# Stick-breaking sums by pairs of heads, as one-pass products of a signed triangle with high and low halves

**Profiler page.** One profiled execution on the slowest core, in us unless ns is written; L12 is line 12 of the kernel. 1 busy time (PEld: TensorE's weight loads), 2 busy tenths in 40 slices (PEclk: granted clock), 3 DMA queues, 4 the chain that ended last, 5 costly groups with the idle time before them and its releaser, 6 DMA issues.

```text
span 930.9 us, 20440 instructions
## 1 busy us (share of the span) xinstructions
PE 915.0 (98%) x8848; PEld 869.1 (93%) x8848; DVE 671.3 (72%) x973; ACT 555.9 (60%) x856; POOL 7.9 (1%) x12
## 2 busy tenths in 40 slices
PE   8999999999999999999999999999999999999997
PEld 7988799999999999878999999999989899989897
DVE  6999667866654679976777666448698679588575
ACT  6964566644433588355764544338587667486575
POOL 0100000000000001000000000000000000000000
PEclk9999999999999999999999999999999999999999
DMA  9541224665555544211466655554544335454232
GB/s 322 206 157 65 64 74 177 239 224 205 198 181 194 180 171 137 98 64 47 145 249 234 257 190 184 200 205 137 180 139 136 127 129 187 153 176 141 93 136 86
DMA packets 24313, 150.94 MB, mean 162 GB/s; under 512 B 2976, under 2 KB 3616, under 8 KB 7200
## 3 DMA queue, kind: packets, MB, share of 16 engines
q1 hardware_dynamic: 24080, 149.37, 45.3%
q10 hardware_dynamic: 144, 0.26, 0.1%
HBM read 147.26 MB, written 1.05 MB: 159 GB/s over the span
## 4 chain that ended last, share of the span: by engine, by line
PE 70%; DVE 19%; ACT 7%; issue 3%; DMA 1%; SPq 1%; DVEq 0%; ACTq 0%
PE bank L1992 9%; PE bank L1990 9%; PE bank L1991 9%; DVE w_lo L277 6%; PE bank L2014 4%; PE bank L2012 4%; PE bank L2013 3%; PE bank L2222 3%; PE bank L2223 3%; PE bank L2224 3%; ACT w_hi L271 2%; PE bank L2261 1%; PE bank L1121 1%; PE bank L2262 1%; PE bank L2263 1%
## 5 line engine op out<-in xcount | busy, mean ns | idle before, releaser
L277 DVE TENSOR_TENSOR w_lo<-w_raw,w_hi 128x1024 fp32r<-128x1024 f32 x256 | 306.1, 1225 | 106.2 <-ACT w_hi L271 105.6
L271 ACT ACTIVATE w_hi<-w_raw 128x1024 fp32r<-128x1024 f32 x256 | 259.5, 1053 | 202.1 <-PE bank L1992 103.6
L1990 PE MATMUL bank<-act_hi,w_hi 128*128 128x256 f32 x704 | 194.5, 276 | 0.0
L1991 PE MATMUL bank<-act_lo,w_hi 128*128 128x256 f32 x704 | 194.3, 276 | 0.0
L1992 PE MATMUL bank<-act_hi,w_lo 128*128 128x256 f32 x704 | 194.3, 276 | 0.0
L1990 PEld LDWEIGHTS bank<-act_hi,w_hi 128*128 128x128 f32 x704 | 132.2, 188 | 0.1
L1991 PEld LDWEIGHTS bank<-act_lo,w_hi 128*128 128x128 f32 x704 | 132.2, 188 | 0.0
L1992 PEld LDWEIGHTS bank<-act_hi,w_lo 128*128 128x128 f32 x704 | 132.2, 188 | 0.0
L2222 PE MATMUL bank<-act_hi,w_hi 128*128 128x256 f32 x352 | 100.0, 284 | 0.8 <-DVE w_lo L277 0.5
L2223 PE MATMUL bank<-act_lo,w_hi 128*128 128x256 f32 x352 | 97.5, 277 | 0.0
L2224 PE MATMUL bank<-act_hi,w_lo 128*128 128x256 f32 x352 | 97.4, 277 | 0.0
(11 more groups left out here) (378 smaller groups left out, 1972.8 us busy)
## 6 DMA issues: line engine op xcount, KB each, us to landing
w_raw<-in_w_ffn SPq DMA_DIRECT2D x66, 1024.0 KB, 4.8
w_raw<-in_w_mix SPq DMA_DIRECT2D x62, 1024.0 KB, 4.9
small_w<-in_small SPq DMA_DIRECT2D x2, 1280.0 KB, 7.7
w_raw<-in_w_mix SPq DMA_DIRECT2D x8, 256.0 KB, 6.5
x_res<-in_x_channels SPq DMA_DIRECT2D x4, 256.0 KB, 6.0
probs<-in_w_mix SPq DMA_DIRECT2D x2, 512.0 KB, 7.8
probsT<-in_w_mix SPq DMA_DIRECT2D x1, 1024.0 KB, 10.1
mem<-in_mem_channels SPq DMA_DIRECT2D x1, 1024.0 KB, 7.3
```

Source lines behind the costliest of these rows:

```text
L271: self.nc.scalar.activation(hi, self.piece(self.raw_slot(g), p), ACT.Copy).then_inc(self.hi_ready, 1)
L277: self.nc.vector.tensor_tensor(lo, self.piece(self.raw_slot(g), p), hi.bitcast(fp32), ALU.subtract).then_inc(self.lo_ready, 1)
L1990: TE.matmul(o, hi[:, w], HI[:, k, :], start=(k == 0 and x == 0), stop=False)
L1991: TE.matmul(o, hi[:, w], LO[:, k, :], start=False, stop=False)
```

**Timings so far.**

| what | before |
| --- | --- |
| time, median of 3 runs (lowest, highest) | 933.3 us (931.84, 933.4) |
| the profiled execution's own time, and its span | 932.74 us, 930.9 us |
| TensorE busy | 915.0 us (98%) |
| VectorE busy | 671.3 us (72%) |
| ScalarE busy | 555.9 us (60%) |
| granted TensorE clock, mean | 0.999 |
| TensorE busy from 635 to 900 us (both second mixing blocks) | 263.19 of 265 us |
| first layer: first sums, turn, second group's later scores start | 710.38, 719.99, 728.06 us |
| second layer: the same | 852.40, 861.56, 869.62 us |
| masking by the signed mask (VectorE, L2340) | 4 times, 1358 ns each |

**Reference program.**

```python
z = jnp.einsum('bhqd,bhkd->bhqk', qb, kb) * scale
past = jnp.arange(q1)[None, :] < jnp.arange(q0, q1)[:, None]
log_beta = jax.nn.log_sigmoid(z)
log_one_minus = jnp.where(past, log_beta - z, 0.0)
later = lax.cumsum(log_one_minus, axis=3, reverse=True) - log_one_minus
w = jnp.where(past, jnp.exp(log_beta + later), 0.0)
outs.append(jnp.einsum('bhqk,bhkd->bhqd', w, vb))
```

**Modification.** The signed mask is gone: the masked scores carry a large negative bias, and the sign moves into the triangle and the full matrix. Both are rounded by ScalarE to the one-pass type, and each softplus is split into a high half (ScalarE) and a low half (VectorE, into memory of the memory attention's inputs, which is free after chunk 11). The sums are made for a pair of heads with eight products of 256 columns, in two banks. All sums now stand behind chunk 11 and the first part of chunk 12: one pair, the turn, one pair, the products with the values, the first scores of the second group, one pair. The absolute values are taken by ScalarE for three heads at a time from the masked scores. The arguments are formed for each pair with two operations. In ScalarE's list the first two weights go behind the second half of chunk 12 and the values of chunk 11.

```diff
-    put("sbneg", np.where(past, -1.0, 0.0))
-    put("trisb", row >= col)
+    put("trisb", np.where(row >= col, -1.0, 0.0))
+    put("allsb", np.full((P, P), -1.0))
...
-    LM = K.sb("sb_lom", [P, 6, 384], c=c)
+    LM = K.sb("sb_lom", [P, 6, 384], f32r, c=c)
+    REST = [x.rearrange("p k t -> p (k t)")[:, at_:at_ + 768].rearrange("p (h n) -> p h n", h=2)
+            for x, at_ in ((MLO, 0), (MLO, 768), (MHI, 0))]
+    SIGNS = K.sb("sb_signs", [P, 2, P], f32r, c=c)
...
-    def stick_sums(pe, h):
-        pe.wait_ge(*at("sb_lom", 1 + h // 3))
-        if h < 2:
-            pe.wait_ge(*at("sb_abs", 6))
+    def stick_sums(pe, i):
+        if i == 0:
+            pe.wait_ge(*at("sb_abs", 1))
             pe.wait_ge(*at("sb_zm", 6))
         else:
-            pe.wait_ge(*at("sb_arg", h - 1))
-        o = banks[4 + h % 2]
-        TE.matmul(o[:, 0:T], cst("trisb"), LM[:, h, 0:T], start=True, stop=False)
-        TE.matmul(o[:, P:T], cst("ones"), LM[:, h, T:384], start=False, stop=True)
-        TE.matmul(o[:, T:384], cst("trisb"), LM[:, h, T:384], start=True, stop=True).then_inc(*up("sb_sum"))
+            pe.wait_ge(*at("sb_arg", 2 * i))
+        pe.wait_ge(*at("sb_lom", 3 + i))
+        tri, full = SIGNS[:, 0, :], SIGNS[:, 1, :]
+        near, far = two(banks[4][:, :]), two(banks[5][:, 0:T])
+        for e in range(2):
+            TE.matmul(near[:, e, :], tri, LM[:, 2 * i + e, 0:T], start=(e == 0), stop=False)
+            TE.matmul(near[:, e, :], tri, REST[i][:, e, 0:T], start=False, stop=False)
+        pair = slice(2 * i, 2 * i + 2)
+        TE.matmul(near[:, :, P:T], full, LM[:, pair, T:384], start=False, stop=False)
+        TE.matmul(near[:, :, P:T], full, REST[i][:, :, T:384], start=False, stop=True)
+        TE.matmul(far[:, :, :], tri, LM[:, pair, T:384], start=True, stop=False)
+        TE.matmul(far[:, :, :], tri, REST[i][:, :, T:384], start=False, stop=True).then_inc(*up("sb_sum"))
...
+    def stick_signs(act):
+        act.wait_ge(sem("second_in"), 16)
+        for i, name in enumerate(("trisb", "allsb")):
+            ins = S.activation(SIGNS[:, i, :], cst(name), ACT.Copy)
+        ins.then_inc(*up("sb_abs"))
+
+    def stick_abs(act, x):
+        act.wait_ge(*at("sb_zm", 3 * x + 3))
+        w = slice(3 * x, 3 * x + 3)
+        S.activation(LL[:, w, :], ZS[:, w, :], ACT.Abs, bias=cst("zero")).then_inc(*up("sb_abs"))
...
+    def stick_hi(act, x):
+        act.wait_ge(*at("sb_lom", x + 1))
+        w = slice(3 * x, 3 * x + 3)
+        S.activation(LM[:, w, :], LL[:, w, :], ACT.Copy).then_inc(*up("sb_l"))
+
     def stick_weights(act, h):
-        act.wait_ge(*at("sb_arg", h + 1))
+        act.wait_ge(*at("sb_arg", h - h % 2 + 2))
...
-        ch(V.scalar_tensor_tensor(LL[:, w, :], ZS[:, w, :], 0.0, LL[:, w, :], ALU.max, ALU.add))
-        ch(V.tensor_tensor(LM[:, w, :], LL[:, w, :], BC("sbneg", 3), ALU.mult), "sb_lom")
...
+        ch.post(V.scalar_tensor_tensor(LL[:, w, :], ZS[:, w, :], 0.0, LL[:, w, :], ALU.max, ALU.add), "sb_lom")
+
+    def stick_lo(dve, ch, i):
+        if i == 0:
+            st.used(dve, Q_MV + 1)
+        dve.wait_ge(*at("sb_l", 4 if i else 2))
+        pair = slice(2 * i, 2 * i + 2)
+        ch.post(V.tensor_tensor(REST[i], LL[:, pair, :], LM[:, pair, :].bitcast(fp32), ALU.subtract), "sb_lom")
+
+    def stick_args(dve, ch, i):
+        dve.wait_ge(*at("sb_sum", i + 1))
+        pair = slice(2 * i, 2 * i + 2)
+        ch.post(V.tensor_tensor(LL[:, pair, 0:T], two(banks[4][:, :]), ZS[:, pair, 0:T], ALU.add), "sb_arg")
+        ch.post(V.tensor_tensor(LL[:, pair, T:384], two(banks[5][:, 0:T]), ZS[:, pair, T:384], ALU.add), "sb_arg")
...
+        proj(pe, 11)
+        proj(pe, 12, (0,))
         stick_sums(pe, 0)
+        soft_turn(pe, 0)
         stick_sums(pe, 1)
-        proj(pe, 11)
-        stick_sums(pe, 2)
-        stick_sums(pe, 3)
-        soft_turn(pe, 0)
-        proj(pe, 12, (0,))
-        stick_sums(pe, 4)
-        stick_sums(pe, 5)
         soft_values(pe, 0)
         soft_scores(pe, 1, 0)
+        stick_sums(pe, 2)
         proj(pe, 12, (1,))
         soft_scores(pe, 1, 1)
...
+        stick_hi(act, 1)
         st.split_hi(act, 11, 0)
         st.split_hi(act, 11, 1)
         soft_exp(act, 0, 0)
         soft_exp(act, 0, 1)
         st.split_hi(act, 12, 0)
+        st.split_hi(act, 12, 1)
+        values_sb(act, 11)
         stick_weights(act, 0)
         stick_weights(act, 1)
-        st.split_hi(act, 12, 1)
-        values_sb(act, 11)
         soft_copy(act, 0)
         stick_weights(act, 2)
         stick_weights(act, 3)
...
-        stick_args(dve, ch, 0)
-        stick_args(dve, ch, 1)
         soft_div(dve, ch, 0, 0)
         st.split_lo(dve, 12, 0)
         soft_div(dve, ch, 0, 1)
+        stick_lo(dve, ch, 0)
+        stick_lo(dve, ch, 1)
         st.split_lo(dve, 12, 1)
+        stick_args(dve, ch, 0)
+        stick_lo(dve, ch, 2)
+        stick_args(dve, ch, 1)
+        st.split_lo(dve, 13, 0)
         stick_args(dve, ch, 2)
-        stick_args(dve, ch, 3)
-        st.split_lo(dve, 13, 0)
-        stick_args(dve, ch, 4)
-        stick_args(dve, ch, 5)
         soft_max(dve, ch, 1, 0)
```

More of the change, by code:

```diff
@@ L90 @@
                    ("rotc", 128), ("dup", 128), ("dil", 384)])
-_columns("second", [("sbneg", 384), ("sbbias", 384), ("trisb", 128), ("cos2", 256), ("sin2", 256)])
+_columns("second", [("sbbias", 384), ("trisb", 128), ("allsb", 128), ("cos2", 256), ("sin2", 256)])
 def constants():
@@ L2184, in stage_mix2 @@
     LL = K.sb("sb_l", [P, 6, 384], c=c)
-    LM = K.sb("sb_lom", [P, 6, 384], c=c)
+    LM = K.sb("sb_lom", [P, 6, 384], f32r, c=c)
+    REST = [x.rearrange("p k t -> p (k t)")[:, at_:at_ + 768].rearrange("p (h n) -> p h n", h=2)
+            for x, at_ in ((MLO, 0), (MLO, 768), (MHI, 0))]
+    SIGNS = K.sb("sb_signs", [P, 2, P], f32r, c=c)
     if layer == 1:
-        after.buffers(*(x.rearrange("p h n -> p (h n)")[:, 0:KT * T] for x in (ZS, LM)))
+        after.buffers(*(x.rearrange("p h n -> p (h n)")[:, 0:KT * T] for x in (ZS, LL)))
     value2 = lambda col, w, s: PV[:, col // 256, s, col % 256:col % 256 + w]
     rows = lambda x: slice(64 * (x % 2), 64 * (x % 2) + 64)
-    BC = lambda name, n: cst(name).rearrange("p (h c) -> p h c", h=1).to_broadcast([P, n, 384])
     def channel_major(q):
@@ L2278, in stick_scores @@
         if h >= 2:
-            pe.wait_ge(*at("sb_abs", h - 1))
             pe.wait_ge(*at("sb_zm", h - 1))
@@ L2309, in stage_mix2 @@
     SB_SCALE = HD ** -0.5
[L2311 to L2314, removed]
+    def stick_signs(act):
[7 more added lines that the diff above has]
+        S.activation(LL[:, w, :], ZS[:, w, :], ACT.Abs, bias=cst("zero")).then_inc(*up("sb_abs"))
     def stick_masked(dve, ch, h):
-        dve.wait_ge(*at("sb_abs", h + 1))
+        dve.wait_ge(*at("sb_s", h + 1))
         ch.post(V.scalar_tensor_tensor(ZS[:, h, :], banks[4 + h % 2][:, 0:384], SB_SCALE, cst("sbbias"),
@@ L2321, in stick_exp @@
     def stick_exp(act, x):
-        act.wait_ge(*at("sb_abs", 3 * x + 3))
+        act.wait_ge(*at("sb_abs", x + 2))
         w = slice(3 * x, 3 * x + 3)
@@ L2329, in stick_log @@
         S.activation(LL[:, w, :], LL[:, w, :], ACT.Ln, bias=cst("one")).then_inc(*up("sb_l"))
+    def stick_hi(act, x):
+        act.wait_ge(*at("sb_lom", x + 1))
+        w = slice(3 * x, 3 * x + 3)
+        S.activation(LM[:, w, :], LL[:, w, :], ACT.Copy).then_inc(*up("sb_l"))
     def stick_weights(act, h):
-        act.wait_ge(*at("sb_arg", h + 1))
+        act.wait_ge(*at("sb_arg", h - h % 2 + 2))
         S.activation(LL[:, h, :], LL[:, h, :], ACT.Exp, bias=cst("zero")).then_inc(*up("sb_w"))
     def stick_softplus(dve, ch, x):
-        dve.wait_ge(*at("sb_l", x + 1))
+        dve.wait_ge(*at("sb_l", 2 * x + 1))
         dve.wait_ge(*at("sb_zm", 3 * x + 3))
         w = slice(3 * x, 3 * x + 3)
-        ch(V.scalar_tensor_tensor(LL[:, w, :], ZS[:, w, :], 0.0, LL[:, w, :], ALU.max, ALU.add))
-        ch(V.tensor_tensor(LM[:, w, :], LL[:, w, :], BC("sbneg", 3), ALU.mult), "sb_lom")
-    def stick_args(dve, ch, h):
-        dve.wait_ge(*at("sb_sum", h + 1))
-        ch.post(V.tensor_tensor(LL[:, h, :], banks[4 + h % 2][:, 0:384], ZS[:, h, :], ALU.add), "sb_arg")
+        ch.post(V.scalar_tensor_tensor(LL[:, w, :], ZS[:, w, :], 0.0, LL[:, w, :], ALU.max, ALU.add), "sb_lom")
[10 more added lines that the diff above has]
+        ch.post(V.tensor_tensor(LL[:, pair, T:384], two(banks[5][:, 0:T]), ZS[:, pair, T:384], ALU.add), "sb_arg")
     CAUSAL, FULL = [P, T], [T, T]
@@ L2621, in _ @@
         st.split_hi(act, 4, 1)
-        stick_abs(act, 0)
-        stick_abs(act, 1)
+        stick_signs(act)
         st.split_hi(act, 5, 0)
@@ L2626, in _ @@
         mem_hi(act, range(0, 4))
-        stick_abs(act, 2)
         st.split_hi(act, 6, 0)
         st.split_hi(act, 6, 1)
-        stick_abs(act, 3)
+        stick_abs(act, 0)
         mem_hi(act, range(4, 8))
@@ L2635, in _ @@
         st.split_hi(act, 7, 1)
-        stick_abs(act, 4)
```

(7 more changed lines are left out.)

**Forecast.** TensorE was taken to bound both second mixing blocks, but its 4.8 us saving to be given back and more through waits: 4.6 + 1.7 - 0.4 = 5.9 us, rounded down to 5.5, so 938.8 us, range 934.5 to 942.

**Effect.** The edit cost 0.78% of the run time.

| what | before | after |
| --- | --- | --- |
| time, median of 6 runs (lowest, highest) | 932.92 us (931.58, 933.4) | 939.7 us (937.39, 942.95) |
| ratio, with 95% interval | | 1.0078 (1.0058 to 1.0098) |
| the profiled execution's own time, and its span | 932.74 us, 930.9 us | 939.3 us, 937.5 us |
| TensorE busy from 635 to 900 us | 263.19 of 265 us | 254.18 of 265 us |
| granted TensorE clock, mean | 0.999 | 0.997 |

The kernel became 6.8 us slower. The two profiled executions differ by 6.6 us in their spans, and by 6.70 us already where the later scores of the second layer start. From the first scores of the first softmax group to the later scores of the second group, the first layer took 25.27 us before and 30.27 us after, the second 24.78 and 26.00 us: 6.2 us of the 6.70 lie in these two stretches of the two second mixing blocks.

A forecast was written before the change was run, and what follows sets the result against it.

The forecast's parts named there:

- Products of a pair cost 0.94 us instead of 1.74, 4.8 us in all: TensorE, both second mixing blocks: eight one-pass products replace a pair's sums, 0.94 against 1.74 us; six pairs save 4.8 us.
- The first sums start at 720.7 us, behind the low half: First layer: VectorE's division ends at 719.8, its low half takes some 0.9 us, so sums run from 720.7 to 721.6.
- The late arguments hold the weights, these the copy of the turned probabilities: First layer, ScalarE: arguments until 723.9, two weights (1.1 us), then the copy (1.64 us), ending at 726.6 instead of 722.2.
- The last arguments hold the weights of the last two heads, these the output copy, this the later scores: First layer: arguments 731.0, weights 4 and 5 732.1, output copy 732.7; later scores started at 728.1, about 4.6 us lost.
- the middle heads' weights and the weight splits: First layer, after the turned probabilities' copy (726.6): weights 2 and 3 and two weight splits, done by 729.8, before last sums.
- The second layer loses 1.7 us: Second layer: TensorE is later relative to VectorE; the same chain ends at about 871.3 against 869.6, 1.7 us lost.
- 0.4 us come back upstream: Upstream: 1.36 us less masking on VectorE returns perhaps 0.4 us of TensorE's short waits.
- The predicted sum: Whole kernel: 4.6 + 1.7 - 0.4 = 5.9 us slower.
- Rounding the sum down from 5.9 to 5.5: Whole kernel: 5.9 us of loss taken as 5.5, since a few queue steps may overlap better.
- The low halves between division and arguments: First layer, VectorE: low half of some 0.9 us after the division; another and a weight split before first arguments (until 723.9).

**Why the prediction was right.**

The main cause: at their new places the sums stand in one chain with work of VectorE and ScalarE that is longer than TensorE's own work there, and ScalarE's two copies stand in its list behind weights that end this chain. TensorE waited 5.7 us in the first layer and 3.2 us in the second of the changed kernel, where it had waited 0.3 us before; 2.8 us of that are waits for weight splits that it now reaches sooner, since the sums no longer stand ahead of them, and 5.8 us are waits for the two copies. That is more than the 4.8 us that the products save. With both copies moved ahead of those weights, and all else as changed, the kernel took 934.6 us instead of 939.7.

The new products at the old places took 932.8 us, as before; the old products at the new places took 935.8 us; both together 939.7 us. The places cost 3.0 us by themselves, and 6.9 us with the new products. Read from the chain, and not shown by runs that separate them, that is because these bring low halves and arguments by pairs into it and take from TensorE the work that would have covered the waits. Waits and savings alone do not make up the sum: from the first group's first scores to the second group's later scores the two layers together lost 6.2 us, while 8.6 us of added waits less 4.8 us are 3.8 us. By estimate another 1.6 us are products at half clock in the first layer (the end of chunk 12's first part and the first sums took 3.2 us in the chain, 1.6 us at the steps of the full clock); 0.8 us were not traced.

- **Products of a pair cost 0.94 us instead of 1.74, 4.8 us in all.** Right where the clock was full: in the second layer the first pair's sums start at 864.96 us and the turn behind them at 865.90. But it was TensorE time, not time of the kernel. With the new products at the old places the whole gain went into waits; with ScalarE's output copy taken ahead of the last two heads' weights in addition, the kernel took 930.5 us against 933.05, and half of the gain was seen.
- **The first sums start at 720.7 us, behind the low half.** They started at 720.95 in the chain, but not for that reason alone: the low half was ready at about 720.7, and TensorE, at half clock after its wait, was still at chunk 12. This half clock was not foreseen. The sums took 1.96 us there instead of 0.94. It cost the arguments only 0.23 us, since VectorE was busy with a weight split until 722.7.
- **The late arguments hold the weights, these the copy of the turned probabilities.** Expected for the copy's end 726.6 us, measured 726.6; TensorE waited 1.5 us for it in each layer. That the half clock, which the sum did not have, fell almost wholly into time in which VectorE was busy anyway was luck.
- **The last arguments hold the weights of the last two heads, these the output copy, this the later scores.** Expected 732.7 us, measured 732.63, 4.57 us later than before. Two paths lead from the copy to the last arguments: the prediction names the middle heads' weights and the weight splits (done by 729.8 us; VectorE's ended at 729.83), and the chain took the other, TensorE's products with the values, scores and last sums, which ended at 729.89. That this is one chain and not two waits was shown by cutting it: with the copy of the turned probabilities alone taken ahead of the first two heads' weights the kernel took 941.2 us, and the wait for the output copy grew from 1.4 to 2.6 us; with the output copy taken ahead of the last two heads' weights as well it took 934.55 us.
- **The second layer loses 1.7 us, and 0.4 us come back upstream.** From the first scores to the later ones the second layer lost 1.2 us (24.78 to 26.00); the prediction gives no working for its 1.7. The 0.4 us upstream are not shown: the first layer's scores started at 702.36 instead of 702.79, but the two kernels that differ from the changed one only in the order of ScalarE's copies, behind that point, started them at 702.85 and 703.19. Between the first layer's later scores and the second layer's first ones 0.9 us were lost, not foreseen: 0.5 us of that is one wait for a weight split near 792 us, which shows again with both copies taken ahead of the weights and does not with the low halves made early, so its cause stays open. From these terms (-0.4, +5.0, +0.9, +1.2) come the 6.7 us. The predicted sum has 4.2 us up to the first layer's later scores, where 4.57 were measured, and 1.7 us behind them, where 2.1 were measured; but only 1.2 of these lie in the second layer, so that this term came near was luck. Rounding the sum down from 5.9 to 5.5, for steps that might overlap better, was not borne out.
- **The low halves between division and arguments.** They were a named link of the chain. Made early, in memory of their own, they gave 937.7 us, 2.0 us less than the changed kernel, with intervals that just overlap (ratios to before 1.0035 to 1.0059 against 1.0058 to 1.0098); the profile shows 0.5 us of it, in the second layer. In the first layer the sums ran at half clock there and VectorE waited 1.91 us for them. How much is the low halves' own stays open.

What stays open besides: how the rest of the 3.9 us that places and products cost together beyond the places alone divides into arguments by pairs and half clock. Neither was run by itself.

On single durations: a low half took 953 ns for 768 columns. The Trainium skill, "VectorE: DVE Perf Modes", in its section on the TRN2 errata, gives (N + 151) / 0.96 ns for a float32 addition of two tensors; for the low half, a subtraction, the estimate by it is 957 ns, and the trace agrees.

**What to carry to other kernels.**

When an engine is busy 98% of the time, a cheaper instruction for it pays only where the other engines' lists deliver before it arrives: follow each semaphore through the lists, in order, before and after. An engine that runs a fixed list waits at the first entry whose input is late, so a copy that others need must not stand behind entries that wait for a longer chain; and of two copies in one chain, moving only the first moves the wait. Split a change into its places and its arithmetic and run both halves: here neither half alone showed the loss of the two.

**What the runs showed of the hardware.**

A wait on TensorE can cost more than its own length. In the changed kernel, after a stretch of 2 us in which TensorE was busy for 0.49 us, and a second one with 1.28 us, the granted clock was 0.50 for 2 us, and the step of a one-pass product of 256 columns rose from 0.12 to 0.21 us (on the chain of waits only 0.23 us of this were seen, since VectorE was busy meanwhile). It does not follow each wait: in the kernel with the old products at the new places TensorE was busy 0.22 us of the stretch from 716 to 718 us, and the clock stayed at 1.00 there and in the next stretch:

```profile
716.00:718.00 2.00, 0.22 (x2) 1.00 0.00 0
718.00:720.00 2.00, 2.00 (x17) 1.00 0.00 0
```

That wait lasted 2.0 us; in the kernel with the low halves made early a wait of 2.0 us at the same place was followed by a granted clock of 0.62 from 718 to 720 us and of 0.53 from 720 to 722 us.

The Trainium skill, "TensorE: Matmul & The Clock Gate", section "What's actually happening", names two states of the clock, 1.2 GHz when the engine is idle and 2.4 GHz when it is busy; the steps of 0.21 and 0.12 us fit two such levels, and the values between 0.50 and 1.00 in the windows are means over stretches that hold both. The changed kernel's runs also spread more than those of before, 5.6 us against 1.8 us. Its slowest run, 942.95 us, has the lowest mean clock of the six, 0.993, and its fastest, 937.39 us, the highest, 0.998; but the second fastest, 938.77 us, has the second lowest, 0.995, so the clock alone does not order the runs.
